# Another order of the expert tiles in a two-layer mixture-of-experts trunk

**Profiler page.** The page is one execution under the profiler, slowest core; times in us unless marked ns, Lnnn a source line. Parts: engine busy times, 40 slices in busy tenths (PEclk is TensorE's granted clock), DMA queues, the critical chain, the costliest instruction groups (busy, mean ns, idle before and its releaser), DMA issues. The chain is left out here.

```text
span 1028.9 us, 16021 instructions
## 1 busy us (share of the span) xinstructions
PE 868.5 (84%) x6734; PEld 428.5 (42%) x6734; DVE 327.2 (32%) x714; ACT 181.4 (18%) x337; POOL 61.8 (6%) x142
## 2 busy tenths in 40 slices
PE   3649849999999998379999999986599999999940
PEld 2314423333333332157888788854233333333210
DVE  5545482121112111163440138247211111112117
ACT  2201311000000000022111580454010000000003
POOL 1000001000001100000000000000101000001000
PEclk9869869999999999779999999978699999999985
DMA  7999779999999999898022002225999999999986
GB/s 265 413 414 373 305 303 403 421 420 402 334 413 419 384 424 422 332 385 313 24 82 82 1 0 82 82 89 194 373 379 310 315 316 402 421 392 420 421 311 244
DMA packets 58697, 310.90 MB, mean 302 GB/s; under 512 B 8157, under 2 KB 11533, under 8 KB 27897
## 3 DMA queue, kind: packets, MB, share of 16 engines
q1 hardware_dynamic: 46272, 278.45, 68.6%
q0 software_dynamic: 6336, 17.83, 4.8%
q10 hardware_dynamic: 6017, 13.58, 3.6%
HBM read 294.16 MB, written 21.28 MB: 307 GB/s over the span
## 5 line engine op out<-in xcount | busy, mean ns | idle before, releaser
L753 PE MATMUL banks<-ring,work 128*32 128x512 f32 x1872 | 272.0, 600 | 7.0 <-DMA ring<-in_moe_w_up_dram 5.3
L753 PE MATMUL banks<-work 128*32 128x512 f32 x624 | 141.5, 593 | 0.0
L753 PEld LDWEIGHTS banks<-ring,work 128*32 128x32 f32 x1872 | 72.6, 111 | 135.6 <-issue 130.2
L775 PE MATMUL banks<-ring,work 128*32 128x512 f32 x1008 | 127.6, 592 | 0.0
L966 PE MATMUL banks<-hT,ring 128*128 128x272 f32 x512 | 118.6, 393 | 1.1 <-issue 0.8
L966 PEld LDWEIGHTS banks<-hT,ring 128*128 128x128 f32 x512 | 96.9, 190 | 22.8 <-issue 2.0
L1749 DVE SCALAR_TENSOR_TENSOR work<-banks,work 128x512 f32<-128x512 f32 x44 | 33.0, 751 | 188.6 <-PE banks L775 187.8
L753 PE MATMUL banks<-hT,work 128*32 128x512 f32 x320 | 71.9, 594 | 0.0
L775 PEld LDWEIGHTS banks<-ring,work 128*32 128x32 f32 x1008 | 36.3, 110 | 71.8 <-issue 71.8
L1736 DVE TENSOR_TENSOR work<-work,banks 128x512 f32<-128x512 f32 x22 | 15.1, 687 | 147.1 <-PE banks L753 147.1
L775 PE MATMUL banks<-work 128*32 128x512 f32 x240 | 57.1, 593 | 4.4 <-DMA ring<-in_moe_w_down_dram 2.5
(11 more groups left out here) (286 smaller groups left out, 873.6 us busy)
## 6 DMA issues: line engine op xcount, KB each, us to landing
ring<-in_w_mod_dram SPq DMA_DIRECT2D x48, 1024.0 KB, 23.8
ring<-in_moe_w_up_dram SPq DMA_DIRECT2D x48, 1024.0 KB, 10.9
ring<-in_moe_w_gate_dram SPq DMA_DIRECT2D x42, 1024.0 KB, 10.1
ring<-in_moe_w_down_dram SPq DMA_DIRECT2D x42, 1024.0 KB, 11.7
work<-in_moe_w_gate_dram SPq DMA_DIRECT2D x14, 1024.0 KB, 10.8
work<-in_moe_w_down_dram SPq DMA_DIRECT2D x14, 1024.0 KB, 12.9
work<-in_moe_w_up_dram SPq DMA_DIRECT2D x12, 1024.0 KB, 10.2
hT<-in_moe_w_gate_dram SPq DMA_DIRECT2D x8, 1024.0 KB, 11.1
```

What stands on the lines that cost most here:

```text
L753: last = pe.matmul(bank[part][c0:c0 + cn, :], xe[b][:, k, c0:c0 + cn], w[:, kk, :], start=(k == 0), stop=(k == DC - 1))
L775: last = pe.matmul(bank[2 + half][c0:c0 + cn, :], hidT[b][:, k, c0:c0 + cn], w[:, kk, half * HALF:(half + 1) * HALF], start=(k == 0), stop ...
```

**Starting point.**

| what | before |
|---|---|
| time, median of 3 runs | 1032.02 us (1030.29 to 1033.68) |
| span of the profiled execution, whose own time is not given apart | 1028.9 us |
| PE (TensorE matmul) busy | 868.5 us, 84% |
| PEld (TensorE weight load) busy | 428.5 us, 42% |
| DVE (VectorE) busy | 327.2 us, 32% |
| DMA, mean over the span | 302 GB/s, 310.90 MB |

**Task.**

```python
def moe(h, router_w, router_b, w_gate, w_up, w_down):
    t = h.reshape(-1, D)
    ...
    gates = jnp.sum(jax.nn.one_hot(idx, N_EXPERTS, dtype=jnp.float32) * wts[..., None], axis=1)
    hg = jnp.einsum('td,edf->tef', t, w_gate)
    hu = jnp.einsum('td,edf->tef', t, w_up)
    hid = jax.nn.silu(hg) * hu * gates[..., None].astype(t.dtype)
    out = jnp.einsum('tef,efd->td', hid, w_down)
```

**Change tried.**

`PLACE_ORDER` is another list. All that hangs on it at build time follows: the tile in which a place's groups lie, the order of the loads, the slot of each piece, which of the late `w_mod` pieces are issued before `load_second`, and the rows at which a place begins.

```diff
     GROUP_CAPS = [4] * 3 + [3] * 5 + [2] * 5 + [1] + [3] * FIXED
-    PLACE_ORDER = [*range(RANKED, NE), *range(RANKED)]
+    PLACE_ORDER = [*range(RANKED, NE), 3, 8, 4, 9, 5, 10, 6, 11, 7, 12, 13, 0, 1, 2]
+    assert sorted(PLACE_ORDER) == list(range(NE))
     GROUP_OF = [p for p in PLACE_ORDER for _ in range(GROUP_CAPS[p])]
     NTILE = len(GROUP_OF) // 4
     TILE_POS = [GROUP_OF[4 * t:4 * t + 4] for t in range(NTILE)]
```

**Forecast.** The prediction took TensorE and the weight loads to run almost level in the expert stages; removing 10 us of weight waits and 6 us behind layer 0 gave 1032 - 10 - 6 = 1016 us, range 1005 to 1031.

**Outcome.** About level: a run takes 0.31% more time than it did.

The changed kernel takes 1034.82 us (median, 1032.88 to 1037.51), the kernel before 1031.38 us beside it: a ratio of 1.0031, 95% interval 1.0023 to 1.0039. It is a little slower. The profiled execution has a span of 1035.2 us.

The account below looks back on a forecast made before the run.

Parts of the forecast that it names:

- no more than two of them follow one another, light tiles rebuild the lead of the loads: Expert tiles: at most two tiles with two new experts in succession, the last three needing one each, so weight waits vanish.
- The expected 10 us from the waits for weights: Expert tiles: waits for weights vanish, 5.1 us in layer 0 and about 5 in layer 1, all on TensorE's path.
- The side claim of the forecast: Last tiles: single 128-row matmuls should cost as much as four 32-row ones side by side.
- The expected 6 us behind layer 0: Behind layer 0: about five late modulation pieces land under the last tiles, taking 6 us off the 21.1 us summed-rows wait.
- the two gains that the forecast adds up: 10 us from vanished waits for weights and 6 us off the wait for summed rows behind layer 0.
- The named way to the other side: Tiles 6 and 7: 18 slots allow no lead, costing 2 x 8 us per layer; about 1054 us; slower had chance 0.09.

**Why the prediction was wrong.**

The forecast was 1016 us, faster by 16; the kernel became 0.31% slower, 1034.82 against 1031.38 us. The new order gained behind layer 0 (from its last expert matmul to the first matmul of the LRU, the recurrence of layer 1) and in layer 1's tiles, 5.4 and 1.7 us, and lost more in layer 0's tiles and at the end of the program, 6.0 and 4.1 us. The main cause is that the tiles with one new expert stand last, where they are of no use to the loads. The first eight tiles now need 78 weight pieces of 1 MB instead of 60, these come too late for TensorE, and tiles 5 to 8 of layer 0 take some 13 us longer than without waits.

**The step that failed: "no more than two of them follow one another, light tiles rebuild the lead of the loads".** (A heavy tile has two new experts, a light one has one; the lead is the time by which weights land before the matmul that needs them.) From this the forecast took that all waits for weights vanish, 10 us. It looked at neighbours and not at the running sum. The first eight tiles have 13 of the 16 experts in the new order, 10 in the old. In layer 0, 7 pieces had landed at the first expert matmul. The down matmuls of the eighth tile need the 78th load. The other 71 at 2.5 us each, and the gathers and scatters, which the forecast left out (17.83 MB over 22 tiles, at 420 GB/s about 1.9 us a tile), make 71 x 2.5 + 8 x 1.9 = 193 us; those matmuls come 48 steps of 3.77 us, 181 us, after the first if nothing waits. (A tile without waits takes 22.64 us; the forecast had put it at 22.1.) So about 12 us had to be waited. The trace has this: the DMA moves 420 GB/s all the way, the lead is down to 0.1 us in tile 4, and the 78th load lands 192.7 us after the first expert matmul. A light tile between two heavy ones only holds the lead; it doesn't rebuild it (15.3, 15.0, 9.1, 9.7 us in tiles 2 to 5 of layer 1, of which 2 and 4 are heavy). Then the last three tiles need 15 us of loads each and take 22, and the DMA falls to 206 GB/s in the last 10 us of layer 0's tiles, transfer time that the middle lacked.

With two of the four-group experts moved in among the others, and the rest of the rule kept, the tiles took 253.7 and 254.9 us instead of 263.0 and 258.6, and the kernel 1021.06 us, 1.2% below the kernel before on the same chip. That shows that the running sum of needed weights sets the stall, not the neighbourhood of two heavy tiles, which that order keeps. With only one of them in front, layer 0 gained 3.3 us and layer 1 nothing (0.2): at its start the lead was already as long as the 18 weight slots allow in that order, about 25 us.

**The expected 10 us from the waits for weights** were a size with the wrong sign in layer 0: its tiles went from 257.0 to 263.0 us. In layer 1, with 27 us of lead at the start, the waits of 5.5 us at the end became a stall of about 5 us in tiles 7 and 8, and the tiles went from 260.3 to 258.6 us. A tile with one 128-row matmul in the place of four of 32 rows takes 22.07 us instead of 22.64; the last three are such tiles, and 3 x 0.57 us is as much as that whole difference. The side claim of the forecast that such a matmul costs no more held.

**The expected 6 us behind layer 0** came out as 5.4, in the place foretold, but the size is partly luck. The forecast's reason was that slots free from tile 8 on let about five late pieces of modulation weights land under the last tiles. What costs the time is the last scatter, the store of a tile's result rows, for which the sum of the rows waits: before, the late pieces landed around it, and 8.5 us passed from its issue to the loads that wait for it; afterwards seven late pieces landed ahead of it, and it took 3.3. With the late pieces held to the steps of the kernel before, nothing changed (41.6 us behind layer 0, 41.1 in the changed kernel), since they still landed ahead of the scatter; so the slots that come free earlier weren't what it took. Issued at the last expert matmul they brought 8.7 us back, and the kernel took 1043.68 us. The late pieces were in by the scatter because the expert weights had landed 8 us earlier and because the stall had made the tiles longer. With two four-group experts moved in among the others, the transfers ended at the same time, but the tiles ended 12 us earlier, the scatter took 7.9 us, and the stage behind layer 0 45.9 us, against 46.5 in the kernel before. In layer 0 the two gains that the forecast adds up were thus not had together in any run.

**Not seen at all: the end of the program.** The forecast has no term for it. The slots of the last loads (residual rows, gate, gain; 2.8 MB) follow from the order as well. Before, the two slots of the largest, 2 MB, were free before the last down matmuls, and it went out 17.6 us ahead of the last scatter; now one of them is read by the very last matmul, all four loads go out within 1.5 us ahead of the scatter, and the scatter takes 8.8 us to what waits for it instead of 4.7. With these loads alone moved to slots that are free one or two tiles earlier it took 3.3 us, and the kernel 1029.62 us, 0.21% faster than the kernel before (ratio 0.9979, 0.9966 to 0.9992). So the 4 us at the end are what turns this change from a small gain into a loss.

**The named way to the other side** was near in layer 0: a full deficit of 16 us a layer from tiles 6 and 7 was foretold, some 13 us came in layer 0 and 5 in layer 1. But it blamed the 18 slots. In the stalled tiles of layer 0 a piece landed 27 to 38 us after its slot came free, so it was the rate of the DMA that held them.

**What to carry to other kernels.**

Where weights stream at about the rate at which they are used, add up the bytes needed by each step and the bytes that can have landed by then, along the whole stage; counting heavy tiles in a row isn't enough. Light work at the end leaves the DMA idle when nothing needs it, and light work in front counts only up to what the buffers can hold, so spread it. And look up which late transfers take their buffers from the new order: a small scatter that everything waits for should not meet them. Where the rate of the transfers is the limit, waits that vanish in one stage can come back in the next.

**What the runs showed of the hardware.**

One scatter of a tile's rows took from 3.3 us with no loads beside it to 8.8 us beside 2.8 MB of loads, from its issue to the transfers that wait for it. It doesn't stand behind all that is queued: with five 1 MB loads issued 1.5 us ahead, the last of which landed at 445.8 us, the scatter was through by 438.05. The Trainium skill, "DMA: Bandwidth & Descriptors", section "Queues, rings and completion order", says that each DMA engine takes turns between the queues that have work for it, a packet at a time; these two times agree with that as far as the scatter came through ahead of the last loads; what share of the engines it got beside them, no run here shows.
